# Gate-sum rows by transposes of a column, and key products made once per chunk for two scan directions

### What does this kernel compute?

```python
def _gated_delta(q, k, v, beta, g, s0):          # q, k unit-norm; g = log decay
    ...
    gc = jnp.cumsum(to_s(g), axis=-1)
    diff = gc[..., :, None] - gc[..., None, :]
    decay = jnp.where(tril, jnp.exp(jnp.where(tril, diff, 0.0)), 0.0)
    kb = kc * bc[..., None]
    lmat = jnp.where(strict, jnp.einsum('nbhcd,nbhed->nbhce', kb, kc) * decay, 0.0)
    tmat = lax.linalg.triangular_solve(eye + lmat, ...)
    u = tmat @ (vc * bc[..., None])
    wk = tmat @ (kb * jnp.exp(gc)[..., None])
    qk = jnp.where(tril, jnp.einsum('nbhcd,nbhed->nbhce', qc, kc) * decay, 0.0)
    qg = qc * jnp.exp(gc)[..., None]
    kg = kc * jnp.exp(gc[..., -1:] - gc)[..., None]
    ...

o_f, s_f = _gated_delta(q, k, v, beta_f, g_f, s0_fwd)
o_b, s_b = _gated_delta(rev(q), rev(k), rev(v), rev(beta_b), rev(g_b), s0_bwd)
```

### What was edited?

The row of gate sums is no longer summed by a matmul with a triangle: the sums exist already as a column (`gc`), and four transposes, one per head, of that column broadcast to 128 columns put them into a row on all partitions. GpSimd's masked copies of g go. The groups are ordered by chunk (`PREPARED`: 0, 1, 4, 2, 3), both directions of a chunk one after the other, and the products of keys with keys and with queries are made once for a pair of groups and read by both directions. Two more tiles `LTp` keep the masked key products until the chunk of the other direction has come; sums of both directions are then made for two scan steps at a time. With the order of the chunks the substitutions, the packing and the unpacking move: the substitution for chunks 0 and 1 begins at tile 20 (before 17), and part of the last one stands in scan steps 0 and 1; the last unpacking is issued in step 2 (before 1).

```diff
@@ -226,7 +226,6 @@
         spots = [at_g + 24 * B + 2048 * i for i in range(10)]
         per = lambda name: [sb(f"{name}{d}", [P, HEADS, P], F32, at=spots.pop(0)) for d in range(2)]
         DT = per("DT")
-        gtri = DT
         Erow, LTp, QKp, qgp = per("Erow"), per("LTp"), per("QKp"), per("qgp")
         spots = [at_g + 20 * B + 2048 * i for i in range(2)]
         kep = per("kep")
@@ -238,6 +237,7 @@
 
         early = [at_g + 32 * B + 6144, at_g + 32 * B + 8192, at_g + 36 * B + 6144, at_g + 36 * B + 8192]
         Tc0, NTa, LT, Rc0 = (sb(n, [P, HEADS, P], F32, at=at) for n, at in zip(("Tc0", "NTa", "LT", "Rc0"), early))
+        LTp += [sb(f"LTk{d}", [P, HEADS, P], F32, at=early[d]) for d in range(2)]
         spots = [at_h + 2048 * i for i in range(20)] + [at_g + 40 * B + 2048 * i for i in range(5)] + \
                 [at_g + 8 * B + 2048 * i for i in range(5)]
 
@@ -359,15 +359,15 @@
 
         cv_rdy, qs_rdy, q2_rdy, ssm, ss_rdy, st_rdy, qn_rdy = (sem(n) for n in (
             "cv_rdy", "qs_rdy", "q2_rdy", "ssm", "ss_rdy", "st_rdy", "qn_rdy"))
-        k_mm, u_read = sem("k_mm"), sem("u_read")
+        k_mm, u_read, kk_rdy = sem("k_mm"), sem("u_read"), sem("kk_rdy")
         cc_rdy, u_rdy, uc_rdy, y_rdy, z_rdy = (sem(n) for n in ("cc_rdy", "u_rdy", "uc_rdy", "y_rdy", "z_rdy"))
         wab_h, wab_rdy, ab_mm, ab_ev = (sem(n) for n in (
             "wab_h", "wab_rdy", "ab_mm", "ab_ev"))
         tok_tr, tok_evA, tok_evB = sem("tok_tr"), sem("tok_evA"), sem("tok_evB")
         act_g, dve_g, gsum = sem("act_g"), sem("dve_g"), sem("gsum")
         pair = lambda n: [sem(f"{n}{d}") for d in range(2)]
-        gtri_rdy, row_rdy, erow_rdy, rowm, kk_rdy, dt_rdy, lt_rdy, qk_rdy = (pair(n) for n in (
-            "gtri_rdy", "row_rdy", "erow_rdy", "rowm", "kk_rdy", "dt_rdy", "lt_rdy", "qk_rdy"))
+        row_rdy, erow_rdy, rowm, dt_rdy, lt_rdy, qk_rdy = (pair(n) for n in (
+            "row_rdy", "erow_rdy", "rowm", "dt_rdy", "lt_rdy", "qk_rdy"))
         x_mm, xm_rdy, tr_mm, tt_mm, t_rdy, lev_rdy = (sem(n) for n in (
             "x_mm", "xm_rdy", "tr_mm", "tt_mm", "t_rdy", "lev_rdy"))
         t0_rdy, r0_rdy = (lambda n: (lev_rdy, 7 * n + 1)), (lambda n: (lev_rdy, 7 * n + 3))
@@ -413,6 +413,16 @@
         def chunk(n, d):
 
             return n if n == 0 or d == 0 else NC - n
+
+        PREPARED = (0, 1, 4, 2, 3)
+
+        def step(c, d):
+
+            return c if c == 0 or d == 0 else NC - c
+
+        def lt_of(i, d):
+
+            return LTp[2 * (i % 2) + d]
 
         def o_first(n, d):
 
@@ -512,14 +522,17 @@
             w_mi_v = w_mi[0].rearrange("(k p) f -> p k f", p=P)
 
             def prep_store(g):
-                n, d = divmod(g, 2)
-                if d == 1:
-                    sp.wait_ge(ls_rdy, n + 1)
-                    sp.dma_start(lt_view(n), LTp[1][:, :, :]).then_inc(st_lt, 16)
-                sp.wait_ge(qk_rdy[d], n + 1)
+                i, d = divmod(g, 2)
+                n = step(PREPARED[i], d)
+                if d == 1 and i % 2 == 0:
+                    for e in range(0 if i else 1, 2):
+                        sp.wait_ge(ls_rdy, i + e if i else 1)
+                        sp.dma_start(lt_view(step(PREPARED[i], e) if e == 0 else NC - PREPARED[i] if i else 0),
+                                     LTp[e][:, :, :]).then_inc(st_lt, 16)
+                sp.wait_ge(qk_rdy[d], i + 1)
                 sp.dma_start(view(d_qk[n, d], [[CW, P], [1, CW]]), QKp[d][:, :, :]).then_inc(st_qk[d], 16)
-                if n > 0:
-                    sp.wait_ge(qg_rdy[d], n)
+                if i > 0:
+                    sp.wait_ge(qg_rdy[d], i)
                     sp.dma_start(view(d_qg[n, d], [[CW, P], [1, CW]]), qgp[d][:, :, :]).then_inc(st_qk[d], 16)
                     sp.dma_start(view(d_ke[n, d], [[CW, P], [1, CW]]), kep[d][:, :, :]).then_inc(st_qk[d], 16)
 
@@ -527,7 +540,7 @@
 
                 if b > 0:
                     sp.wait_ge(u_read, b)
-                sp.wait_ge(st_lt, 16 * (2 * b + chunks_of(b)))
+                sp.wait_ge(st_lt, 16 * (3, NC, NC)[b])
                 m = 16 * chunks_of(b)
                 for d in range(2):
                     for odd in range(2):
@@ -568,7 +581,7 @@
             def load_lt(n):
                 if n > 0:
                     sp.wait_ge(*nt_rdy(n - 1, 2))
-                sp.wait_ge(st_lt, 16 * (n + 1))
+                sp.wait_ge(st_lt, 16 * NC)
                 sp.dma_start(LT[:, :, :], lt_view(n)).then_inc(in_lt, 16)
 
             for n in range(28):
@@ -588,20 +601,18 @@
                     sp.dma_start(gsm["adt"][:, 8:16], dt_bias.rearrange("a b h -> a (b h)").to_broadcast([P, 8])
                                  ).then_inc(in_tri, 16)
                 g = n - PREP0 - 4
-                if g == 8:
-                    pack(1)
-                    unpack(0)
                 if 0 <= g < GROUPS_DN:
                     prep_store(g)
-                if g == 8:
+                if g == 5:
+                    pack(0)
+                if g == 9:
+                    pack(1)
+                if n == 25:
+                    unpack(0)
                     load_lt(0)
                     load_sel(0)
-                if n == 25:
+                if n == 27:
                     pack(2)
-                if n == 27:
-                    unpack(1)
-                if g == 3:
-                    pack(0)
                 if n == 18:
                     sp.wait_ge(qn_rdy, NC)
                     sp.dma_start(lev[:, :, :], consts[:, C_LEV:C_LEV + LEVELS * P].rearrange("p (a b) -> p a b", b=P)
@@ -613,18 +624,19 @@
                 load_w(U_MO + j, j % 2, w_mo_v[:, :, P * j:P * j + P], KD)
 
             load_sel(1)
+            unpack(1)
             sp.wait_ge(mm_done, U_MO)
 
             def load_ke(n, d):
                 if n > 1:
                     sp.wait_ge(w_mm[d], n - 1)
-                sp.wait_ge(st_qk[d], 16 * (3 * n + 1))
+                sp.wait_ge(st_qk[d], 16 * (3 * NC - 2))
                 sp.dma_start(ke[d][:, :, :], view(d_ke[n, d], [[CW, P], [1, CW]])).then_inc(in_ke[d], 16)
 
             def load_o(n, d):
                 if n > 0:
                     sp.wait_ge(o_mm[d], n)
-                sp.wait_ge(st_qk[d], 16 * (3 * n + 1))
+                sp.wait_ge(st_qk[d], 16 * (3 * NC - 2))
                 sp.dma_start(QK[d][:, :, :], view(d_qk[n, d], [[CW, P], [1, CW]])).then_inc(in_qk[d], 16)
                 if n > 0:
                     sp.dma_start(qg[d][:, :, :], view(d_qg[n, d], [[CW, P], [1, CW]])).then_inc(in_qk[d], 16)
@@ -638,7 +650,7 @@
             for d, state in enumerate((state_f, state_b)):
                 sp.dma_start(Sc[d][:, :, :], state[0, 0].rearrange("h k v -> k h v")).then_inc(in_s[d], 16)
             for n in range(NC - 1):
-                if n == 1:
+                if n == 2:
                     unpack(2)
                 if n + 2 < NC:
                     load_sel(n + 2)
@@ -917,12 +929,15 @@
 
             def row(n, d):
 
-                pe.wait_ge(gtri_rdy[d], n + 1)
                 if n == 0:
                     pe.wait_ge(qn_rdy, NC)
-                if n > 0:
+                    pe.wait_ge(dve_g, 2)
+                else:
                     pe.wait_ge(dt_rdy[d], n)
-                pe.matmul(ps[4 + d][:, :], ones_t, gtri[d][:, :, :], start=True, stop=True).then_inc(row_rdy[d], 1)
+                for h in range(HEADS):
+                    last = pe.matmul(hs(ps[4 + d], h), gsm["gc"][:, d, PREPARED[n], h:h + 1].to_broadcast([P, P]),
+                                     ident[:, :], start=h == 0, stop=True, is_transpose=True, skip_group_check=True)
+                last.then_inc(row_rdy[d], 1)
 
             def mask_row(n, d):
                 if n > 0:
@@ -930,20 +945,21 @@
                 pe.matmul(ps[4 + d][:, :], identb[:, :], negb[:, d:d + 1, :].to_broadcast([P, HEADS, P]),
                           start=False, stop=True, skip_group_check=True).then_inc(rowm[d], 1)
 
-            def products(n, d):
-
-                t = chunk(n, d) * P
-                if n == 0 and d == 0:
+            def products(i):
+
+                t = PREPARED[i] * P
+                if i == 0:
                     pe.wait_ge(qn_rdy, NC)
                     pe.wait_ge(dve_g, 2)
                 else:
-                    pe.wait_ge(lt_rdy[1 - d], n + d)
-                    pe.wait_ge(qk_rdy[1 - d], n + d)
+                    for d in range(2):
+                        pe.wait_ge(lt_rdy[d], i)
+                        pe.wait_ge(qk_rdy[d], i)
                 for h in range(HEADS):
                     kt = qkv[:, 4 + h, t:t + P]
                     pe.matmul(hs(ps[6], h), kt, kt, start=True, stop=True)
                     last = pe.matmul(hs(ps[7], h), kt, qkv[:, h, t:t + P], start=True, stop=True)
-                last.then_inc(kk_rdy[d], 1)
+                last.then_inc(kk_rdy, 1)
 
             def k_spread(t):
 
@@ -1036,7 +1052,8 @@
                 g = n - PREP0 - 1
```

(101 more changed lines are left out.)

### What does the profiler show before the change?

The page is one execution under the profiler, slowest core; times in us unless marked ns, Lnnn a source line. Parts: engine busy times, 40 slices in busy tenths (PEclk is TensorE's granted clock), DMA queues, the critical chain, the costliest instruction groups (busy, mean ns, idle before and its releaser), DMA issues.

```text
span 1361.3 us, 23995 instructions
## 1 busy us (share of the span) xinstructions
PE 1331.0 (98%) x9351; PEld 1290.7 (95%) x9351; DVE 822.2 (60%) x1453; ACT 541.5 (40%) x890; POOL 99.3 (7%) x80
## 2 busy tenths in 40 slices
PE   6999999999999999999999899999999999999997
PEld 5788899999999999999999799999999999999997
DVE  5323388877933324665598768556987778762223
ACT  5111245443622215644233354335643443552223
POOL 0000000000000000001341575000000000000000
PEclk8999999999999999999999999999999999999999
DMA  9687723332122223222454453122233233222223
GB/s 373 238 305 278 278 63 94 93 92 81 52 86 72 73 72 85 71 61 70 136 150 124 109 136 110 47 83 88 63 94 88 67 92 92 60 86 73 70 72 134
DMA packets 220953, 153.53 MB, mean 113 GB/s; under 512 B 22173, under 2 KB 205766, under 8 KB 217798
## 3 DMA queue, kind: packets, MB, share of 16 engines
q1 hardware_dynamic: 219416, 151.68, 36.0%
q10 hardware_dynamic: 1454, 0.68, 0.2%
HBM read 140.41 MB, written 11.93 MB: 112 GB/s over the span
## 4 chain that ended last, share of the span: by engine, by line
PE 94%; DVE 2%; issue 2%; DMA 1%; ACT 1%; SPq 1%; POOL 0%; DVEq 0%; ACTq 0%; POOLq 0%
PE ps L685 49%; PE ps L843 27%; PE ps L1215 3%; PE ps L737 2%; PE ps L1271 1%; PE ps L785 1%; PE ps L1201 1%; PE ps L1062 1%; DMA ada_w<-in_w_ada 1%; PE ps L944 1%; PE ps L945 1%; PE ps L925 1%; PE ps L994 1%; PE ps L747 1%; PE ps L1113 1%
## 5 line engine op out<-in xcount | busy, mean ns | idle before, releaser
L1307 ACT ACTIVATE w_hi<-w_raw 128x1024 fp32r<-128x1024 f32 (+1 forms) x114 | 116.9, 1026 | 418.2 <-PE ps L685 334.2
L1846 DVE TENSOR_TENSOR w_lo<-w_raw,w_hi 128x1024 fp32r<-128x1024 f32 (+1 forms) x114 | 136.8, 1200 | 163.8 <-ACT w_hi L1307 160.0
L685 PE MATMUL ps<-h_hi,w_hi 128*128 128x320 f32 x864 | 206.1, 320 | 0.1
L685 PE MATMUL ps<-h_lo,w_hi 128*128 128x320 f32 x864 | 199.7, 312 | 0.0
L685 PE MATMUL ps<-h_hi,w_lo 128*128 128x320 f32 x864 | 199.4, 312 | 0.0
L685 PEld LDWEIGHTS ps<-h_hi,w_hi 128*128 128x128 f32 x864 | 146.3, 190 | 15.6 <-issue 15.4
L685 PE MATMUL ps<-g_hi,w_hi 128*128 128x320 f32 x660 | 150.9, 310 | 0.0
L685 PE MATMUL ps<-g_lo,w_hi 128*128 128x320 f32 x660 | 150.3, 309 | 0.0
L685 PE MATMUL ps<-g_hi,w_lo 128*128 128x320 f32 x660 | 150.3, 309 | 0.0
L685 PEld LDWEIGHTS ps<-h_hi,w_lo 128*128 128x128 f32 x864 | 146.9, 190 | 0.0
L685 PEld LDWEIGHTS ps<-h_lo,w_hi 128*128 128x128 f32 x864 | 146.6, 190 | 0.0
(11 more groups left out here) (349 smaller groups left out, 2597.8 us busy)
## 6 DMA issues: line engine op xcount, KB each, us to landing
ada_w<-in_w_ada SPq DMA_DIRECT2D x36, 1024.0 KB, 6.6
w_raw<-in_w_ffn_in SPq DMA_DIRECT2D x54, 512.0 KB, 4.7
w_more<-in_w_ffn_in SPq DMA_DIRECT2D x30, 512.0 KB, 4.7
w_raw<-in_w_ffn_out SPq DMA_DIRECT2D x34, 448.0 KB, 3.5
w_raw<-in_w_mix_in SPq DMA_DIRECT2D x28, 512.0 KB, 3.8
w_raw<-in_w_ffn_out SPq DMA_DIRECT2D x17, 512.0 KB, 3.7
w_raw<-in_w_mix_out SPq DMA_DIRECT2D x8, 512.0 KB, 3.9
d_qk<-QKp SPq DMA_DIRECT2D x10, 256.0 KB, 2.4
```

Source lines behind the costliest of these rows:

```text
L685: last = pe.matmul(to[a_slot][b], w, m[:, k0 + k, part[b]], start=start and k == 0 and n == 0, stop=stop and k == kt - 1 and n == 2)
L1307: nc.scalar.activation(w_hi[:, slot, 0:kt * P], w_raw[:, slot, 0:kt * P], ACT.Copy).then_inc(hi_ready, 1)
L1846: nc.vector.tensor_tensor(w_lo[:, slot, 0:kt * P], w_raw[:, slot, 0:kt * P], w_hi[:, slot, 0:kt * P].bitcast(F32), ALU.subtract).then_inc( ...
```

### What were the times without the change?

| | us |
|---|---|
| median of 3 runs | 1365.02 (1364.65 to 1365.84) |
| profiled execution: its own time | 1363.12 |
| its span in the trace | 1361.3 |
| TensorE matmul busy (PE) | 1331.0 (98%) |
| TensorE weight load busy (PEld) | 1290.7 (95%) |
| VectorE busy (DVE) | 822.2 (60%) |
| ScalarE busy (ACT) | 541.5 (40%) |
| GpSimd busy (POOL) | 99.3 (7%) |
| share of TensorE in the chain that ended last | 94% |

### Faster or slower?

About level: a run takes 0.47% more time than it did.

The kernel after took 1369.72 us (median of six runs, 1367.09 to 1375.01) beside 1364.84 us for the kernel before: ratio 1.0047, 95% interval 1.0033 to 1.0061. It is slower by about 5 us, where 12.7 us less had been forecast. The profiled execution took 1367.09 us, with a span of 1365.3 us.

The account below looks back on a forecast made before the run. TensorE was taken to bound the mixer's 28 input tiles. From 1365.0 us, 13.0 us shed by TensorE and 0.7 us for a narrower row came off and about 1.0 us was added: 1352.3 us, between 1349.0 and 1357.0.

Parts of the forecast that it names:

- the moved substitution and its unpacking: Rows moved into scan steps 0 and 1, unpacking one step later: mostly in VectorE's and GpSimd's slack, 1 us allowed.
- TensorE bounds the stretch and sheds 13.0 us there: 28 input tiles of the mixer: TensorE runs without a gap, so the 13.0 us it sheds come off the end.
- five sets of products less: Input tiles, TensorE: key products made for five chunks, no longer ten chunk-direction pairs, saving 8.9 us.
- transposes in place of the row matmul: Input tiles, TensorE: four transposes (0.45 us) replace one matmul (0.86 us) in each of ten rows, saving 4.1 us.
- VectorE's lateness: Input tiles: VectorE, busy 9.79 of 10 us, catches up in the later, shorter tiles, with up to 1 us lost.
- a narrower substitution row at the start of the scan: Start of scan: it replaces the widest row just ahead of the first new values, worth about 0.7 us.
- The strongest way to the slower side: Last chunk's late unpacking and late VectorE hold up last tiles and scan steps, 14 us or more: about 1367 us; slower 0.03.

Follow-up runs that it names:

- the kernel with both cures: Kernel after, with first substitution ended at start of VectorE's tile 22 and products of groups 1 and 7 read ahead of convolution's products: 1357.22 us, ratio to before 0.9952.

### Why was the prediction wrong?

The step that failed is that the moved substitution and its unpacking would fall in slack, for which the prediction allowed 1 us. What decided the outcome is an order of issues that it did not follow. The change moved VectorE's first substitution from tiles 17 to 20 to tiles 20 to 23, and put its unpacking in the single transfer queue ahead of the weight load of tile 26. The queue stood there until the substitution was done at 728.5 us, then issued eight stores and waited for them to land before it issued the loads of the result; the weights of tile 26 were asked for at 737.0 us, and TensorE waited 9.9 us for them and then ran its next 5 us at half clock. With nothing but the end of the substitution moved in VectorE's order from the end of its tile 23 to the start of its tile 22, the weights were asked for at 727.8 us, the wait of 9.9 us was gone and the time fell from 1369.7 to 1360.2 us: this shows it. VectorE did the same work, and sooner, so its amount of work in these tiles is not the cause. With nothing but the order of the queue changed, the wait for the weights vanished, but only 5.4 us came back, since VectorE then waited 5.7 us for the unpacking before its second substitution, TensorE waited 4.1 us for VectorE and 2.2 us for ScalarE, and its clock fell again (0.53 in the 5 us behind the wait). The cause is the pair: a late result, and a queue in which other loads wait for it.

Point by point:

- That TensorE bounds the stretch and sheds 13.0 us there, 8.9 us by five sets of products less and 4.1 us by transposes in place of the row matmul: right in size. With the waits for the products taken away, the tiles from the first row of gate sums to tile 25 took 115.6 us beside 129.1 us before, 13.5 us less; with the substitution ended earlier and the queue as the change has it they took 116.5 us, 12.6 us less.
- That VectorE's lateness would cost up to 1 us in these tiles: too small. TensorE waited 1.8 us twice, 3.7 us in all, to overwrite products that VectorE had not read, as VectorE did 5.6 us of convolution products first. In the kernel before the same work takes 3.5 us: one product of it was 2.1 us longer (3.08 us for 1.01) where GpSimd's multiplications of 632.6 to 635.8 us now ran beside it. Reading the products first gave 3.8 us back (3.0 us by the ratios); it took this product out of the overlap too, so the shares of the order and of the overlap are not separated. The term was estimated from a busy share (9.79 us of 10), which says nothing of where in the tile VectorE reads the products, nor of what will run beside it. The transposes alone, in the kernel before, gave 1.3 us and not 4.2, since 2.4 us came back as the same kind of wait, 2.0 us of it where VectorE had the first rows of a substitution ahead of the reading.
- That the moved substitution and unpacking fall in the slack: this step failed. It weighed only the last substitution and unpacking, in the scan, and there the 1 us was about right: the scan was 0.8 us longer. The first unpacking, ahead of the weight loads of tiles 26 and 27, was left out and cost 12.2 us. The sum also entered about 1.0 us once, where its text allowed up to 1 us for VectorE's lateness and 1 us for the moved work. The strongest way to the slower side was sought in the last unpacking and in each scan step, and gave about 1367 us; that its 14 us come near the 12.2 us lost elsewhere is luck.
- That a narrower substitution row at the start of the scan is worth 0.7 us: gained and lost again. The first new values come 17.1 us behind the first triangular product, where it was 18.6 us. The widest row with its copy stands just ahead of the new values two steps later, and from the first to these it takes 31.7 us where it took 30.2. In the kernel after (timeline of VectorE):

```profile
809.19 0.74 DVE L2311 TENSOR_TENSOR sub_tmp<-sub_n,sub_x 128x225 f32<-128x225 f32 x1
809.96 0.39 DVE L2314 TENSOR_REDUCE sub_x<-sub_tmp 128x15 f32<-128x225 f32 x1
810.39 0.94 DVE L2319 COPY sub_xt<-sub_x 128x256 f32<-128x256 f32 x1
811.35 1.29 DVE L2477 TENSOR_TENSOR VN<-ps,s_beta 128x512 f32<-128x512 f32 x2
```

- The clock was not in the sum. TensorE, idle for 9.9 us, came back at a granted clock of 0.50 for 5 us, which turned a wait of 9.9 us into a loss of 12.2 us in the two tiles. The Trainium skill, page "TensorE: Matmul & The Clock Gate", section "HAM oscillation — how this bites in real kernels", describes the same course, a TensorE that waits for a transfer and finds its clock throttled when it resumes; the trace agrees.

Where the tile order and the reads are both mended, the change is worth 7.3 us (1364.5 to 1357.2 us, ratio 0.9952) of the 13.0 us that TensorE sheds. Of the rest the trace shows 1.7 us in tiles 26 and 27, where VectorE, with the substitutions pushed towards the end, copies tokens late, and a scan of 94.0 us where it was 87.5. At its start TensorE waits 2.4 us for VectorE (1.4 before), and its clock is 0.72 in the 5 us from 755 on; with the substitution alone ended earlier it was 0.66 there and the scan 3.4 us longer, while it stayed at 1.00 in the kernel before. Later in this execution TensorE waits 4.2 us for VectorE behind one instruction (GpSimd and VectorE, start us, us):

```profile
820.70 6.02 POOL L2749 TENSOR_TENSOR yc_lo<-yc,yc_hi 128x640 fp32r<-128x640 f32 x4
820.96 6.30 DVE L2461 SCALAR_TENSOR_TENSOR Re<-Rc,rows,Re 128x512 f32<-128x512 f32 x1
```

It ends only behind the four of GpSimd. In the kernel after the same instruction beside the same four took 1.83 us, and GpSimd's four 7.96 us. What decides between the two was not shown, nor how many of the executions have the long one.

What stays open: the runs of the kernel after lie further apart than those of before (1367.1 to 1375.0 beside 1362.7 to 1365.8 us), and the longer ones have the lower mean clock (0.991 at a span of 1365.3 us, 0.986 at 1373.2 us). The profile is of the shortest. In the four kernels without the wait of 9.9 us that also carry the whole change the runs spread over 2.9 to 4.9 us, with mean clocks of 0.989 to 0.994. That the long wait makes the clock vary more from run to run would fit; it was not shown.

### What carries over to other kernels?

When a change moves work that feeds a transfer, write down the queue's issues in order and, for each wait in it, the time at which it is released; the price falls on whatever stands behind, here the weights of a tile that has nothing to do with the moved work. Where a faster engine runs beside one that reads its results, look at where in its own order the reader reads and at what runs beside it there, not at its busy share. A releaser that was itself idle (VectorE, for 13.0 us) is not the cause: follow the chain on to the queue.

### What was not expected of the hardware?

VectorE and GpSimd hold each other up far beyond one instruction. In the profiled execution of the kernel with both cures, GpSimd began four elementwise instructions in a row just before VectorE began one that reads two SBUF operands. GpSimd's timeline:

```profile
820.70 6.02 POOL L2749 TENSOR_TENSOR yc_lo<-yc,yc_hi 128x640 fp32r<-128x640 f32 x4
```

VectorE's timeline:

```profile
820.96 6.30 DVE L2461 SCALAR_TENSOR_TENSOR Re<-Rc,rows,Re 128x512 f32<-128x512 f32 x1
827.19 0.74 DVE L2461 SCALAR_TENSOR_TENSOR Rc<-Rc,rows,Rc 128x512 f32<-128x512 f32 x1
```

TensorE's timeline:

```profile
828.64 0.65 PE L1088 MATMUL ps<-ident,Re 128*128 128x128 f32 x4 [4.16 <-DVE Re L2454]
```

An instruction of the same kind and shape takes 0.74 us right behind it; this one takes 6.30 us and ends 0.5 us after the last of the four. TensorE waited 4.16 us for what follows it. That explains most of the scan's 94.0 us in that execution, and why it lies 2.3 us above its median. The Trainium skill, page "SBUF — State Buffer", section "SBUF: two separate sides", says that the two engines share a port pair as an exclusive lock, held for a whole instruction, against VectorE instructions with two SBUF inputs; this instruction has two, and the trace agrees that it stands still, but through four of GpSimd's instructions and not one.

The small case is in the kernel after, beside one GpSimd instruction (700.35 to 701.64 us): a substitution product of 25 elements takes 1.02 us:

```profile
700.68 1.02 DVE L2311 TENSOR_TENSOR sub_tmp<-sub_n,sub_x 128x25 f32<-128x25 f32 x1
```

In the kernel before, with GpSimd idle, it takes 0.20 us:

```profile
718.46 0.20 DVE L2286 TENSOR_TENSOR sub_tmp<-sub_n,sub_x 128x25 f32<-128x25 f32 x1
```
